# A two-layer encoder: second mixer reordered, last expert weights in parts, final gain row spread by TensorE

## The diff under test

Three places are touched; some semaphores are merged besides.

Second mixer. VectorE makes the low parts of the features before the meta tokens' parts. TensorE does the meta tokens' key and value products behind all token products instead of behind each chunk. ScalarE rounds weight blocks 2 and 3 earlier, and takes the keys of tiles 1 and 2 before block 5. The low part of block 5 moves from GpSimd to VectorE, and those of blocks 4 and 5 stand behind two key tiles.

Last quad of the second experts. The up matrices come in halves of the contracted dimension, all first halves ahead of all second halves. The second half of the columns of the down matrices comes in two parts of 256 columns, each with products, a copy and scatters of its own.

Final norm. Instead of a DMA that spreads the gain row over 128 partitions late, four rows of 256 are loaded early, and TensorE spreads them with four products of a one-row operand ahead of the last scatter of quad 6. Half of the columns is multiplied with the gain while the rest is computed; ScalarE does one of the last scalings.

```diff
@@ sync (DMA issue) @@
 elif kind == "half_d":
-    cols = slice(half * W, half * W + W)
+    cols = slice(half * W, half * W + (W if half == 0 or l == 0 else W // 2))
     ...
+    if l and i == NU - 1:
+        for j in range(4):
...
+            sp.dma_start(end[:, :, LAST_COLS], src[:, :, LAST_COLS]).then_inc(sem("last_down"), 16)
+elif kind == "moe_w_up" and stage_of(i) == gate_up_stages(NQ - 1)[-1]:
...
+    sp.dma_start(dst.rearrange(...)[:, 0:4, :], src[:, 0:4, :]).then_inc(...)
+    if i == first + 3:
+        for j in range(4):
...
+            sp.dma_start(slots[...].rearrange(...)[:, 4:8, :], src[:, 4:8, :]).then_inc(sem(f"late_up{l}"), 16)
...
-more1 = rest_of_units(1)
-sp.wait_ge(sem("stage_done1"), ...)
-sp.dma_start(gain_last, A["norm_final"]....broadcast_to([P, D])).then_inc(sem("gain_in"), 16)
+for j in range(4):
+    sp.dma_start(gain_rows[32 * j:32 * j + 1, :], A["norm_final"].rearrange("(a n) -> a n", a=4)[j:j + 1, :]).then_inc(sem("gain_in"), 16)
+rest_of_units(1)
@@ gpsimd @@
-low_att(pool, nc.gpsimd, 5, 4)
@@ scalar, second mixer @@
+high_att(2)
 token_squares(2)
+high_att(3)
 act.wait_ge(sem("norm_var"), upto(2) + 3)
 nc.scalar.activation(stats[:, 2, 2, :], stats[:, 2, 1, :], ACT.Sqrt).then_inc(sem("norm_std"), 3)
-for u in range(2, 6):
-    high_att(u)
+high_att(4)
...
+k_squares(1, 1)
+k_squares(2, 2)
+high_att(5)
 act.wait_ge(sem("proj_ps"), PROJ["kv"] + 3)
 nc.scalar.activation(parts[0:2 * NM, :], B[4][0:2 * NM, :], ACT.Copy).then_inc(sem("parts"), 1)
-k_squares(1, 1)
-k_squares(2, 2)
@@ scalar, final norm @@
+act.wait_ge(sem("norm_rcp"), 3)
+nc.scalar.activation(hn[:, 2, 0:W], hn[:, 2, 0:W], ACT.Copy, scale=stats[:, 4, 3, 2:3]).then_inc(sem("norm_std"), 1)
@@ vector, second mixer @@
-dve.wait_ge(sem("featT_ps"), 1)
+for c in range(KC):
+    dve.wait_ge(sem("featT_act"), c // 2 * 2 + 2)
+    nc.vector.scalar_tensor_tensor(hnT_lo[:, c, NM:T], B[c // 2][...], gain_att[:, c:c + 1], hnT_hi[:, c, NM:T].bitcast(f32), ALU.mult, ALU.subtract)...
 metaT = junk[:, :].rearrange("p (c n) -> p c n", c=KC)
 link(nc.vector.tensor_tensor(metaT, B[6][...], gain_att[...], ALU.mult))
 link(nc.vector.tensor_copy(meta_parts[:, :, 0:NM], metaT))
 nc.vector.tensor_tensor(meta_parts[:, :, NM:2 * NM], metaT, meta_parts[:, :, 0:NM].bitcast(f32), ALU.subtract).then_inc(sem("featT_dve"), 1)
-for c in range(KC):
-    dve.wait_ge(sem("featT_act"), c // 2 * 2 + 2)
+low_att(dve, nc.vector, 2)
...
-low_att(dve, nc.vector, 2)
-low_att(dve, nc.vector, 4)
...
 key_tile(1, 1)
 key_tile(2, 2)
+low_att(dve, nc.vector, 4)
+low_att(dve, nc.vector, 5)
@@ vector, last quad and final norm @@
+if l and q == NQ - 1:
+    dve.wait_ge(sem("middle_ps"), r + (5 if final else 1))
+    nc.vector.tensor_copy(y[:, 1, 0:W // 2], B[6][:, 0:W // 2]).then_inc(sem("y_dve1"), 1)
+    add_half(base, 0)
+    if final:
+        gained(base, 0)
+    add_half(base, 1)
+    dve.wait_ge(sem("stage_done1"), r * NSTAGE + down_stage(q, 1) + 1)
+    nc.vector.tensor_copy(y[:, 1, W // 2:W], B[3][:, 0:W // 2]).then_inc(sem("y_dve1"), 1)
+    continue
...
+def gained(base, i):
+    dve.wait_ge(sem("h_added1"), (base + NQ - 1) * nadd + i + 1)
+    nc.vector.tensor_tensor(hn[:, tiles[i], 0:W], h[:, ROW[tiles[i]], 0:W], B[0][:, :], ALU.mult)
@@ tensor @@
 for c in range(KC):
+    if c == 4 and u and q == NQ - 1:
+        pe.wait_ge(sem(f"late_up{l}"), r * 64 + 64)
...
+def narrow_down(w, cols, bank):
+    for c in range(2):
+        for j in range(4):
+            at = slice(SLOTS * j, SLOTS * j + SLOTS)
+            last = mm(bank[at, 0:W // 2], heT[:, c, at], w[j][:, c * D + cols.start:c * D + cols.stop], ...)
+    return last
...
-def last_quad(r):
+def last_quad(r, final=False):
     q = NQ - 1
+    if final:
+        pe.wait_ge(sem("gain_in"), 80)
+        for j in range(4):
+            if j:
+                pe.wait_ge(sem("middle_ps"), r + j)
+            mm(B[j // 2][:, j % 2 * 256:j % 2 * 256 + 256], ones[32 * j:32 * j + 1, :], gain_rows[32 * j:32 * j + 1, :], start=True, stop=True).then_inc(sem("middle_ps"), 1)
     scatter(r, q - 1)
     transpose_weights(r, q)
     gate_up(r, q)
     he_transposes(r, q)
-    for half in range(2):
-        down(r, q, (half,))
-        scatter(r, q, (half,))
...
+    down(r, q, (0,))
+    w = [slots[at] for at in arrived(r, down_stage(q, 1))]
+    narrow_down(w, MIDDLE_COLS, B[6]).then_inc(sem("middle_ps"), 1)
+    scatter(r, q, (0,))
+    pe.wait_ge(sem("last_down"), r * 64 + 64)
+    narrow_down(w, LAST_COLS, B[3]).then_inc(sem("stage_done1"), 1)
+    for i, t in enumerate(tiles):
+        for part, cols in enumerate((slice(0, W // 2), slice(W // 2, W))):
+            pe.wait_ge(sem("y_dve1"), r * (NQ + 1) + NQ + part)
+            last = mm(B[[2, 5][i]][:, cols], selgT[...], y[:, 1, cols], start=True, stop=True)
+        last.then_inc(sem("sc_ps1"), 1)
...
 def kv_low(c):
-    pe.wait_ge(sem("featT_dve"), c + 2)
+    pe.wait_ge(sem("featT_dve"), c + 1)
     ...
-    mm(B[4][0:2 * NM, :], meta_parts[:, c, :], att_high(u, cols), start=(c == 0), stop=False)
-    return mm(B[4][0:2 * NM, :], meta_parts[:, c, :], att_low(u, cols), start=False, stop=(c == KC - 1))
...
+pe.wait_ge(sem("featT_dve"), KC + 1)
+for c in range(KC):
+    mm(B[4][0:2 * NM, :], meta_parts[:, c, :], att_high(u, cols), start=(c == 0), stop=False)
+    last = mm(B[4][0:2 * NM, :], meta_parts[:, c, :], att_low(u, cols), start=False, stop=(c == KC - 1))
```

More of the change, by code:

```diff
@@ L72, in build_program @@
     NSEM = 8
+    MIDDLE_COLS, LAST_COLS = slice(W, W + W // 2), slice(W + W // 2, D)
     NSEL = NQ // 2 + 1
@@ L193, in build_program @@
         sq_part = [sel[:, :, :, :].rearrange("p a b c -> p (a b c)")[:, T * i:T * i + T] for i in range(2)]
-        gain_last = slots[RING_ORDER[1][GAIN_AT]][:, 0:D]
+        gain_rows = consts[:, 128:384]
         spent = [0]
@@ L280, in build_program @@
         ATT_HIGH = att_hi + [mix_hi[0], mix_lo[2]]
-        ATT_LOW_POOL = (0, 1, 3, 5)
+        ATT_LOW_POOL = (0, 1, 3)
         spent[0] = 0
@@ L457, in unit @@
                 elif kind == "half_d":
-                    cols = slice(half * W, half * W + W)
+                    cols = slice(half * W, half * W + (W if half == 0 or l == 0 else W // 2))
                     src = A["moe_w_down"][l, e].rearrange("(p c) n -> p c n", c=2)[:, :, cols]
                     sp.dma_start(dst.rearrange("p (c n) -> p c n", c=2)[:, :, cols], src).then_inc(sem(f"weights{l}_{stage_of(i) % NSEM}"), 16)
+                    if l and i == NU - 1:
+                        for j in range(4):
+                            end = slots[slot_of(l, NU - 4 + j)].rearrange("p (c n) -> p c n", c=2)
+                            src = A["moe_w_down"][l, 4 * (NQ - 1) + j].rearrange("(p c) n -> p c n", c=2)
+                            sp.dma_start(end[:, :, LAST_COLS], src[:, :, LAST_COLS]).then_inc(sem("last_down"), 16)
+                elif kind == "moe_w_up" and stage_of(i) == gate_up_stages(NQ - 1)[-1]:
+                    first = FIRST[stage_of(i)]
+                    src = A[kind][l, e].rearrange("(p c) n -> p c n", c=KC)
+                    sp.dma_start(dst.rearrange("p (c n) -> p c n", c=KC)[:, 0:4, :], src[:, 0:4, :]).then_inc(sem(f"weights{l}_{stage_of(i) % NSEM}"), 16)
+                    if i == first + 3:
+                        for j in range(4):
+                            src = A[kind][l, UNITS[first + j][1]].rearrange("(p c) n -> p c n", c=KC)
+                            sp.dma_start(slots[slot_of(l, first + j)].rearrange("p (c n) -> p c n", c=KC)[:, 4:8, :], src[:, 4:8, :]).then_inc(sem(f"late_up{l}"), 16)
                 elif kind != "d":
@@ L587, in _ @@
             first_units1()
-            more1 = rest_of_units(1)
-            sp.wait_ge(sem("stage_done1"), more1 * NSTAGE + stage_of(last_user(1, RING_ORDER[1][GAIN_AT])) + 1)
-            sp.dma_start(gain_last, A["norm_final"].rearrange("(a n) -> a n", a=1).broadcast_to([P, D])).then_inc(sem("gain_in"), 16)
-            for i in range(2):
-                for half in range(2):
-                    cols = slice(half * W, half * W + W)
-                    sp.wait_ge(sem("hn_ready"), HN_BEFORE[4] + 2 * i + half + 1)
-                    sp.dma_start(out[0, i * P:(i + 1) * P, cols], hn[:, 1 + i, cols]).then_inc(sem("out_done"), 16)
+            for j in range(4):
+                sp.dma_start(gain_rows[32 * j:32 * j + 1, :], A["norm_final"].rearrange("(a n) -> a n", a=4)[j:j + 1, :]).then_inc(sem("gain_in"), 16)
+            rest_of_units(1)
+            for i, half in ((0, 0), (0, 1), (1, 0), (1, 1)):
+                cols = slice(half * W, half * W + W)
+                if (i, half) == (1, 0):
+                    sp.wait_ge(sem("norm_std"), upto(4) + 3)
+                else:
+                    sp.wait_ge(sem("hn_ready"), HN_BEFORE[4] + i + half + 1)
+                sp.dma_start(out[0, i * P:(i + 1) * P, cols], hn[:, 1 + i, cols]).then_inc(sem("out_done"), 16)
             sp.wait_ge(sem("out_done"), 64)
@@ L682, in norm @@
```

(106 more changed lines are left out.)

9 lines of the change are left out of this document (3 added, 6 removed).

## What the kernel has to compute

```python
for i in range(2):
    hn = rms_norm(h, norm_mix[i])
    if i == 0:                      # short convolution and gated linear attention
        h = h + conv_gla_mixer(hn, ...)
    else:                           # attention; meta tokens serve as keys only
        h = h[:, N_META:] + gqa_axial_mixer(hn, ...)
    h = h + hierarchical_moe(rms_norm(h, norm_ffn[i]), ...)   # 32 experts, two of them per token
return rms_norm(h, norm_final)

# each expert: w_gate, w_up (1024 x 256), w_down (256 x 1024)
he = silu(x @ w_gate[e]) * (x @ w_up[e]);  out += gates[:, e] * (he @ w_down[e])
```

## Baseline

| | before |
|---|---|
| median of 3 runs | 700.08 us |
| the profiled execution, its time | 701.64 us |
| its span | 699.7 us |
| TensorE products busy | 623.3 us (89%) |
| VectorE / ScalarE / GpSimd busy | 285.0 / 195.4 / 60.4 us |
| mean granted TensorE clock | 0.956 |
| moved by DMA | 233.38 MB, 334 GB/s over the span |
| DMA, 385 to 472 us (the second mixer) | 120 to 229 GB/s |
| DMA, 507 to 665 us (the second experts) | about 420 GB/s |

### One profiled run, no edit

How to read it: one execution, slowest core, us unless ns; L and a number is a source line. 1 busy time by engine, 2 the same in 40 slices (tenths; PEclk the granted TensorE clock), 3 DMA queues, 4 the chain that set the end, 5 groups by cost and what they waited for, 6 DMA issues and landing times.

```text
span 699.7 us, 11447 instructions
## 1 busy us (share of the span) xinstructions
PE 623.3 (89%) x4818; PEld 413.2 (59%) x4818; DVE 285.0 (41%) x615; ACT 195.4 (28%) x381; POOL 60.4 (9%) x34
## 2 busy tenths in 40 slices
PE   6999999989999999699688999997999997676784
PEld 5598999977566474374135775676566463244331
DVE  6346248742222333023226888963213231111223
ACT  4464444333101010010016568844211010000003
POOL 1222223300000000000005700000000000000000
PEclk9999999998999999899899999999899999889888
DMA  9983336989998999999999337559999999999994
GB/s 313 285 266 112 121 122 222 413 309 372 387 414 341 423 422 421 419 423 419 416 387 347 120 122 205 217 229 376 360 424 420 421 421 420 421 421 420 419 403 167
DMA packets 63425, 233.38 MB, mean 334 GB/s; under 512 B 14914, under 2 KB 15220, under 8 KB 41860
## 3 DMA queue, kind: packets, MB, share of 16 engines
q1 hardware_dynamic: 61140, 232.32, 84.6%
q10 hardware_dynamic: 2224, 0.20, 0.2%
HBM read 231.44 MB, written 1.05 MB: 332 GB/s over the span
## 4 chain that ended last, share of the span: by engine, by line
PE 71%; SPq 9%; DMA 8%; DVE 5%; ACT 3%; issue 3%; DVEq 0%; ACTq 0%
PE bank L2045 12%; PE bank L2134 9%; SPq L463 6%; PE bank L2083 6%; PE bank L2110 6%; PE bank L1706 5%; PE bank L1708 5%; PE bank L1707 5%; PE bank L2097 4%; DMA spare<-in_moe_w_up 4%; DMA ring<-in_moe_w_up 4%; SPq L466 3%; PE bank L1723 3%; PE bank L2338 1%; PE bank L2341 1%
## 5 line engine op out<-in xcount | busy, mean ns | idle before, releaser
L2045 PE MATMUL bank<-ring,hnT 128*32 128x256 f32 (+1 forms) x1480 | 125.9, 421 | 23.7 <-DMA ring<-in_moe_w_up 10.7
L2045 PEld LDWEIGHTS bank<-ring,hnT 128*32 128x32 f32 x1480 | 63.8, 117 | 66.9 <-issue 31.7
L2134 PE MATMUL bank<-moe_scratch 128*128 128x512 f32 (+1 forms) x160 | 84.6, 655 | 12.9 <-issue 9.1
L1425 DVE TENSOR_TENSOR h<-bank,h 128x512 f32<-128x512 f32 (+1 forms) x80 | 55.1, 689 | 46.0 <-PE bank L2134 45.7
L2134 PEld LDWEIGHTS bank<-moe_scratch 128*128 128x128 f32 (+1 forms) x160 | 23.9, 180 | 68.2 <-issue 60.9
L1448 DVE TENSOR_TENSOR moe_scratch<-moe_scratch,bank 128x256 f32<-128x256 f32 x16 | 6.7, 421 | 138.0 <-ACT moe_scratch L900 138.0
L2083 PE MATMUL bank<-ring,moe_scratch 128*32 128x512 f32 x404 | 58.6, 596 | 1.2 <-ACT moe_scratch L902 1.2
L2110 PE MATMUL bank<-sel,hn 128*128 128x256 f32 x240 | 59.0, 405 | 0.0
L2110 PEld LDWEIGHTS bank<-sel,hn 128*128 128x128 f32 x240 | 57.9, 336 | 0.0
L1706 PE MATMUL bank<-hnT_hi,mix_hi 128*128 128x272 f32 x192 | 57.1, 298 | 0.0
L1708 PE MATMUL bank<-hnT_lo,mix_hi 128*128 128x272 f32 x192 | 55.6, 290 | 0.0
(11 more groups left out here) (361 smaller groups left out, 987.0 us busy)
## 6 DMA issues: line engine op xcount, KB each, us to landing
ring<-in_moe_w_gate SPq DMA_DIRECT2D x45, 1024.0 KB, 25.1
ring<-in_moe_w_down SPq DMA_DIRECT2D x44, 1024.0 KB, 17.1
ring<-in_moe_w_up SPq DMA_DIRECT2D x41, 1024.0 KB, 23.2
ring<-in_sc_w_in SPq DMA_DIRECT2D x12, 1024.0 KB, 12.1
spare<-in_moe_w_up SPq DMA_DIRECT2D x7, 1024.0 KB, 26.1
tail<-in_moe_w_down SPq DMA_DIRECT2D x7, 1024.0 KB, 11.0
ring<-in_moe_w_gate SPq DMA_DIRECT2D x26, 256.0 KB, 6.9
ring<-in_moe_w_up SPq DMA_DIRECT2D x26, 256.0 KB, 8.5
```

The lines of the kernel that those rows point to most:

```text
L1425: nc.vector.tensor_tensor(hh, B[[7, 4][k % 2]][0:n, :], hh, ALU.add).then_inc(sem(f"h_added{l}"), 1)
L2045: return mm(bank[at, :], xT[:, c, mine], right, start=(c == 0), stop=(c == KC - 1))
L2134: mm(B[[7, 4][k % 2]][0:m, :], selgT[:, TILE_AT[t]:TILE_AT[t] + m], y[:, half, :], start=True, stop=True).then_inc(sem(f"sc_ps{l}"), 1)
```

## Timing with the edit

The edit cost 0.59% of the run time.

| | before | after |
|---|---|---|
| median of 19 runs each | 700.25 us | 704.93 us |
| ratio after / before | | 1.0059, 95% interval 1.0045 to 1.0073 |
| the profiled execution, its time / its span | 701.64 / 699.7 us | 702.48 / 700.7 us |
| mean granted TensorE clock | 0.956 | 0.95 |

A forecast was written before the change was run, and what follows sets the result against it. Bounds: the TensorE, VectorE and ScalarE chain in the second mixer, the weight stream in the second experts, TensorE at the end. 700.1 - 2.0 (mixer) - 0.1 (tail: +2.0 - 1.4 - 0.7) = 698.0 us, range 694.8 to 700.6.

The forecast's parts named there:

- The mixer: Second mixer: making the low features first removes TensorE's 1.90 us standstill; counted as 2.0 us saved at the end.
- The up matrices in halves: Last quad: gate and up products already ran 7.09 us without a gap, so halves of the up matrices save nothing.
- The four gain products: Ahead of quad 6's last scatter: 4 x 0.82 = 3.3 us at the slow pace, which ends earlier; 2.0 us lost.
- The split of the last down matrices and the divided scaling: Tail: splitting takes about 1.4 us out of down, copy and scatter; two engines take 0.7 of 1.41 us scaling.
- The way to the other side that the forecast named: Tail: gain products, each waiting for the one ahead, cost 4.5 us, the split gives nothing; about 702 us, no own chance.

## Afterwards

### Why the prediction was wrong

The main cause: the change put four new products directly behind a jump of TensorE's program, on the path to the end. There they and a second wait for program among them added 7.37 us, where 2.0 had been counted. Moved ahead of the jump, into a wait for weights that still lasted 4.09 us behind them, they cost no time that shows, and the whole change measured 0.9961 of before (0.9936 to 0.9987) in place of 1.0059.

- The mixer, counted with 2.0 us. Right: alone it measured 0.9970 of before (2.1 us, interval 0.6 to 3.6), and the traces of before and after differ by 2.07 us in that section. The 1.90 us for which TensorE had stood until VectorE made the low features are gone; the mixer's edits were timed together, not one by one.
- The up matrices in halves, counted with nothing. Right: the gate and up products ran 7.25 us in the chain of after and 7.09 us before; TensorE reached them after their weights. Where it came earlier the weights were felt: with the reordered mixer alone and whole up matrices TensorE stood 1.04 us for one of them, with halves and no branch 0.41 us. Whether halves are worth something there was not tested.
- The four gain products, counted with 2.0 us. This step failed. It took half the time of a scatter product for each, 4 x 0.82 = 3.3 us, and gave 1.3 us back because the slow stretch would end earlier. Measured, the stretch from the last down product of quad 6 to the first gate product of the last quad grew from 12.28 to 19.65 us, by 7.37. The products took 2 x 2.49 = 4.98 us, 1.25 each: the program holds each until the one ahead has finished, and the granted clock was 0.50 for all of them (with the branch left out, at a granted clock of 1.00, the four took 2.95 us). Besides the stand at the jump (4.30 us, 4.49 before the change) a second one of 3.23 us came among them, which the forecast did not have. Little came back: the scatter took 5.99 us in place of 6.56.
- The second stand is TensorE waiting for its program: it ended 1.4 us behind the end of a 16 KB packet of program, as the first did. With the branch left out it was gone, and the first stand of 4.30 us too (0.9972 of before). With the branch in place and 16 small products added ahead of it, which move the place in the program where the jump lands, it was gone as well, and the kernel measured 1.0000 (0.9982 to 1.0019). The difference to the change is 0.59%, 4.1 us, known to about 1.6 us; the traces give 3.6 us, 3.23 of them the stand. That the jump's target lies near the end of a packet fits all of this, but where it lies was read out in no kernel. The Trainium skill, "Runtime: NRT & Kernel Launch", section "Instruction fetch mechanics", says that the program comes in 16 KiB blocks by DMA, and that a taken branch whose target lies outside the two blocks at hand must wait until the target's block is fetched; the traces agree, with 16 KB packets and 3.92 to 4.49 us at the jump. The same section of the Trainium skill says that crossing from block to block is mostly hidden; right behind the jump it was not, with 3.23 us in one kernel and 2.48 us in another, and the measurement decides.
- The split of the last down matrices and the divided scaling, counted with 2.1 us. The tail behind the first gate product did shrink, by 1.85 us in the trace of after, and the last scaling from 1.41 to 0.75 us as counted. But there TensorE came late, and all weights lay ready. With the gain products moved ahead of the jump that tail took 25.77 us, not less than the 25.43 before: TensorE stood 1.00 us for the first half of the down matrices and did those products in 3.05 us, not 1.92. The whole change in that form (0.9961) differs from the reordered mixer alone (0.9970) by 0.09%, 0.6 us, less than either interval: how much of the tail's saving remains when the weights set the end stays open.
- The way to the other side that the forecast named, gain products at 4.5 us and no use of the split, with 702 us: it named the right operation and nearly its price (4.98 us). It had no second stand, and the split was of use in that trace (1.85 us); the cost was 7.37 us, not 4.5.

In shares of the time before: mixer -0.30%, split and scaling -0.09% (not told from zero), the products +0.39% (0.9961 to 1.0000) and the second stand +0.59% (1.0000 to 1.0059); by their intervals the ratios are known to 0.14 to 0.26%, and so the products' share to about 0.3% and the stand's to about 0.23%.

### What to carry to other kernels

Behind its jump TensorE here first waited 3.9 to 4.5 us for its program, was then at its lower clock for most of the next instructions (granted 0.50 to 0.73 over the row behind the stand), and in two kernels ran out of program again four instructions later. Put new work of an engine ahead of such a jump, into a wait that it has anyway, or leave the jump out where nothing needs it. A row of the profile with "issue" of some microseconds, beside a packet in an instruction queue, is worth testing as such a wait. Here an edit elsewhere in the program made it go, so a difference of half a per cent may be the place of the code and not its work. A saving at the end counts only as far as the stream that feeds it; a tail measured while its engine is late shows more than is left once it is on time.

### What the runs showed that was not expected

- Added work made a kernel faster: 16 small products in a wait for weights moved the code behind them and took the time from 1.0059 to 1.0000 of before.
- The program's next 16 KB packet started 5.7 to 6.1 us behind the packet fetched at the jump, in all seven traces that have the jump, whether TensorE ran meanwhile or stood. All nine stands, seven at the jump and two behind it, ended 1.4 to 1.7 us after such a packet had ended. In five of the seven kernels the next packet came while TensorE was still busy; in the change, and with the gain products moved behind the scatter, TensorE stood for it.
- In one microsecond of the stand the instruction packet shared the DMA engines with weights at 95.6% of their time; whether the packet would come sooner without that load was not tried.
- The old order of the mixer took 38.10 us in one trace and 40.17 in another, the new one 35.94 to 36.03 in six. In before the meta cast took 3.45 us with GpSimd at work on the weights until 377.73 us, and 1.45 us in after, where it began 0.43 us before GpSimd's work ended. In the other trace of the old order, with the four products added to before, cast and subtraction took 1.84 and 2.35 us, all within GpSimd's work; outside it the same subtraction takes 0.29 us. That GpSimd's work is what stretched them fits these rows and was not tested by itself.
